# Attention logits on two 64-row halves of TensorE's array, one product per bank for mask and forget sums, and a sigmoid gate with one statistics pass for retention

## The chip, the cores and the metric

The kernel runs on one core of a Trainium2 chip. The metric is the device time of one execution in microseconds. Five engines work beside each other, each through its own list of instructions, and meet at semaphores: TensorE (PE in the profile, its weight loads PEld), VectorE (DVE), ScalarE (ACT), GpSimd (POOL) and SyncE (SP), which here issues nearly all transfers.

## What is computed

One layer for 256 tokens of width 1024: RMS norm, one input projection, four retention heads of 128 and eight forgetting-attention heads of 64, an output projection, then a mixture of 32 experts of which each token takes four. Cut to what the change touches:

```python
# retention, per head, o = (o_intra + o_inter)
mu = jnp.mean(o, axis=-1, keepdims=True)
var = jnp.mean(jnp.square(o - mu), axis=-1, keepdims=True)
o = (o - mu) * lax.rsqrt(var + GN_EPS)
o = o * jax.nn.silu(g.astype(jnp.float32))
# forgetting attention, F = cumsum log sigmoid(z_f + b_f)
logits = jnp.einsum('bhqd,bhkd->bhqk', q_i, kh) + F_i[..., None] - F[:, :, None, :]
logits = jnp.where(mask[None, None], logits, -jnp.inf)
p = jax.nn.softmax(logits, axis=-1)
# experts: h = xb @ w1[e] + b1[e]; y = clamped_swiglu(h) @ w2[e] + b2[e]
```

## The kernel before

The tokens form two tiles of 128 rows (t = 0 and 1). All weights pass through one ring in SBUF: six slots of 2 MB, which in the expert loop hold one expert (12 MB: four loads of first-layer rows, two of second-layer rows). The input projection passes its chunks through the first four slots, the output projection lies in the last two.

The order of TensorE's work is written out by hand. `project` multiplies one chunk of 512 columns for both tiles (32 records of float32 at L494). The order is: projections of fq, fk, rq, rk with the transposes of fq and fk between them, the attention logits (L543 to L555), the projection of fv, transposes of rq and rk, the projection of rv, transposes of the probabilities (pT), retention scores (L578, L579), the projection of rg (the gate), attention outputs (pv), retention outputs (ro, L613 to L616), the output projection (L622) with the transposes of the retention result between its chunks (`turn_retention`, L633), transposes of h, router logits, token routing, and the expert loop, 32 experts with all 64 slots (L744 first layer, L788 second, L722 the combine product that adds an expert's result to its tokens).

The logits of six groups go to one bank of PSUM each (`QK_GROUPS`: tile, first head, heads, keys). For each head there are three products: queries and keys in float32 (L552) over all 128 rows, where the keys lie in `fkTe` or `fkTo`, whose other 64 rows are zero; the causal mask through an identity in bfloat16 (L553); and the forget sums (L554), for which `augq` and `augk` have six rows for each head, three bfloat16 parts of F and three of ones. GpSimd copies these rows with six small transfers (L430, L433). ScalarE takes the exponentials, DVE maxima and sums.

The gate of retention: ScalarE takes exp(-g) and a copy of g for each tile, then DVE adds one, takes the reciprocal and multiplies (L1113 to L1115). Behind that DVE handles the retention outputs, tile by tile: statistics (L1121, L1124), an inverse root in six small steps with ScalarE's root among them (`inverse_roots`, L983 to L989), four scales (L1128), a product with the gate (L1132). `turn_retention(t)` waits for that product.

The biases of all experts (96 rows of 3072: the same 32 experts three times) are split into three bfloat16 parts by GpSimd (L444 to L460) with two transfers between.

`stay_awake` (L689) issues `WAKING` products of 128 columns that nobody reads (L692), once ahead of the routing and once behind it.

SyncE's queue (L394, L403) holds the loads of an expert's weights; each waits until TensorE has used what lies in its part of the ring.

## Time and profile before

| | |
|---|---|
| median of 3 runs | 1127.4 us (1125.88 to 1129.81) |
| profiled execution | 1125.61 us, its span 1123.7 us |
| TensorE busy | 1024.3 us (91%), granted clock 0.993 in the mean |
| DVE, ScalarE, GpSimd busy | 282.2, 171.2, 33.6 us |
| read from HBM | 426.35 MB |
| expert loop | from 185.6 us on |

Busy shares are means over the stages: the stretch up to 185 us and the expert loop have different limits, and they are read separately below. Times of rows count from the start of the span. A float32 matmul stands in two records, so x32 are 16 instructions.

### The profile page before, as it was taken

The numbers are of one execution on the slowest core, as the hardware profiler recorded it, in microseconds if no ns is written. First come the engines' busy times: TensorE is split into PE (matmuls) and PEld (weight loads), VectorE is DVE, ScalarE is ACT, GpSimd is POOL, SyncE is SP. The second block draws the span as 40 slices with busy tenths as digits, with TensorE's granted clock in tenths as the row PEclk, the third lists the DMA queues.
The fourth block names the chain that finished last, engine by engine and source line by source line (L and its number), as shares of the span: only waits on it lengthen the run. The fifth ranks groups of instructions, "written<-read, shape, count | busy, mean of one in ns | idle before, by whom it ended". The sixth has DMA issues, their size and how long they took to land.

```text
span 1123.7 us, 14668 instructions
## 1 busy us (share of the span) xinstructions
PE 1024.3 (91%) x5968; PEld 399.3 (36%) x5968; DVE 282.2 (25%) x546; ACT 171.2 (15%) x295; POOL 33.6 (3%) x33
## 2 busy tenths in 40 slices
PE   8999988999999999999999999999999999999995
PEld 4455534333333333333333333333333333333331
DVE  3341455222222222222212222222222211111223
ACT  2231103111111111111111111101111111101111
POOL 1110330000000000000000000000000000000000
PEclk9999989999999999999999999999999999999998
DMA  9923544999999999999999999999999999999993
GB/s 344 356 86 98 195 156 159 405 430 428 428 429 428 429 429 429 429 426 429 429 429 429 429 428 428 429 429 429 429 428 427 429 429 429 428 428 429 428 429 152
DMA packets 40476, 428.01 MB, mean 381 GB/s; under 512 B 5968, under 2 KB 6288, under 8 KB 15664
## 3 DMA queue, kind: packets, MB, share of 16 engines
q1 hardware_dynamic: 39440, 425.12, 90.2%
q0 software_dynamic: 864, 2.65, 0.9%
q8 instruction: 9, 0.15, 0.1%
q10 hardware_dynamic: 160, 0.07, 0.0%
q14 instruction: 3, 0.02, 0.0%
HBM read 426.35 MB, written 1.05 MB: 380 GB/s over the span
## 4 chain that ended last, share of the span: by engine, by line
DMA 50%; PE 43%; DVE 4%; ACT 1%; issue 1%; SPq 0%; DVEq 0%; ACTq 0%
DMA ring<-in_w_exp_in 50%; PE psum L744 19%; PE psum L494 9%; PE psum L788 6%; PE psum L722 3%; PE psum L622 1%; PE psum L713 1%; PE psum L479 1%; PE psum L552 1%; ACT arena L816 1%; PE psum L775 1%; DVE arena L1114 1%; DVE arena L1256 1%; DVE arena L1252 1%; DVE arena L1250 1%
## 5 line engine op out<-in xcount | busy, mean ns | idle before, releaser
L744 PE MATMUL psum<-ring,arena 128*64 128x512 f32 x2048 | 470.7, 597 | 28.4 <-DMA ring<-in_w_exp_in 27.6
L744 PEld LDWEIGHTS psum<-ring,arena 128*64 128x64 f32 x2048 | 137.1, 136 | 308.3 <-issue 236.5
L788 PE MATMUL psum<-ring,arena 128*64 128x512 f32 x1024 | 226.8, 595 | 15.0 <-ACT arena L816 15.0
L1219 DVE TENSOR_TENSOR acc<-acc,psum 128x1024 f32<-128x1024 f32 x66 | 80.2, 1217 | 442.5 <-PE psum L722 442.5
L788 PEld LDWEIGHTS psum<-ring,arena 128*64 128x64 f32 x1024 | 70.7, 137 | 150.5 <-issue 127.9
L816 ACT ACTIVATE arena<-psum 128x512 f32<-128x512 f32 (+2 forms) x142 | 73.6, 543 | 300.3 <-PE psum L788 221.2
L944 ACT ACTIVATE arena<-arena 128x512 f32<-128x512 f32 x32 | 20.2, 630 | 516.1 <-DVE arena L1248 516.1
L494 PE MATMUL psum<-ring,arena 128*128 128x512 f32 x224 | 97.9, 595 | 0.0
L1248 DVE TENSOR_SCALAR arena<-psum 128x512 f32<-128x512 f32 x32 | 22.1, 692 | 280.0 <-PE psum L744 280.0
L722 PE MATMUL psum<-arena 64*128 64x512 f32 x264 | 74.2, 640 | 0.7 <-ACT arena L816 0.7
L494 PEld LDWEIGHTS psum<-ring,arena 128*128 128x128 f32 x224 | 42.2, 191 | 51.1 <-issue 50.9
L713 PEld LDWEIGHTS psum<-sel,arena 128*128 128x128 bf16 x1584 | 48.0, 98 | 27.2 <-issue 27.2
L713 PE MATMUL psum<-sel,arena 128*128 128x64 bf16 x1584 | 51.9, 193 | 1.1 <-issue 1.1
L775 PE MATMUL psum<-const,arena 128*128 128x128 f32 x128 | 23.9, 309 | 31.0 <-DVE arena L1256 31.0
L944 ACT ACT_TABLE_LOAD x32 | 41.1, 1283 | 0.6
L775 PEld LDWEIGHTS psum<-const,arena 128*128 128x128 f32 x128 | 17.8, 209 | 57.5 <-DVE arena L1256 57.5
L722 PEld LDWEIGHTS psum<-arena 64*128 64x128 f32 x264 | 20.0, 184 | 48.1 <-issue 46.5
L622 PE MATMUL psum<-ring,mixT 128*128 128x512 f32 x64 | 30.6, 633 | 0.0
L1250 DVE TENSOR_SCALAR arena<-psum 128x512 f32<-128x512 f32 x32 | 22.1, 691 | 5.3 <-PE psum L744 5.3
L1256 DVE TENSOR_TENSOR arena<-arena 128x512 f32<-128x512 f32 x32 | 22.1, 692 | 1.1
L1252 DVE SCALAR_TENSOR_TENSOR arena<-arena 128x512 f32<-128x512 f32 x32 | 22.1, 691 | 1.1
L761 PE MATMUL psum<-arena,sel_row 96*64 96x512 bf16 x128 | 19.3, 379 | 0.0
(185 smaller groups left out, 351.2 us busy)
## 6 DMA issues: line engine op xcount, KB each, us to landing
ring<-in_w_exp_in SPq DMA_DIRECT2D x128, 2048.0 KB, 25.1
ring<-in_w_exp_out SPq DMA_DIRECT2D x64, 2048.0 KB, 22.7
ring<-in_w_in SPq DMA_DIRECT2D x6, 2048.0 KB, 15.4
ring<-in_w_out SPq DMA_DIRECT2D x2, 2048.0 KB, 11.8
ring<-in_w_in SPq DMA_DIRECT2D x4, 512.0 KB, 7.1
const<-in_table SPq DMA_DIRECT2D x1, 1073.0 KB, 14.2
acc<-in_x SPq DMA_DIRECT2D x2, 512.0 KB, 3.9
out<-arena SPq DMA_DIRECT2D x4, 256.0 KB, 2.1
```

The lines of the kernel that those rows point to most:

```text
L494: ins = mm(bank(f"{name}{t}"), uT[:, k, t * P:(t + 1) * P], chunk_ap(name)[:, k, :], start=(k == 0), stop=(k == KC - 1))
L622: ins = mm(bank(f"out{2 * t + n}"), mixT[:, OUT_ORDER[j], t * P:(t + 1) * P], w2[:, j, n * NW:(n + 1) * NW], start=(j == 0), stop=(j == KC ...
L713: ins = mm(psum[:, XT, k * SLOTS:(k + 1) * SLOTS], u_parts[:, s, t, rows], sel[:, t, :], start=(n == 0), stop=(n == 5))
L722: ins = mm(psum[:, at + half, :], cab[rows, t, :], y[rows, :], start=True, stop=True)
L744: ins = mm(psum[half * 64:half * 64 + 64, H0 + n, :], xT[:, k, :], w1[:, k, cols], start=(k == 0), stop=(k == KC - 1))
L775: ins = nc.tensor.transpose(psum[:, AT, j * P:(j + 1) * P], act[:, j:NW:W2_ROWS], ident)
L788: ins = mm(psum[half * 64:half * 64 + 64, Y, :], lhs, w2[:, k, half * NW:(half + 1) * NW], start=False, stop=(k == KC - 1))
L816: return act_i(o, i, ACT.Copy, scale=scale)
L944: act_i(sg, gm, ACT.Sigmoid, scale=ALPHA).then_inc(sg_ready, 1)
L1219: v.tensor_tensor(acc[:, t, :], acc[:, t, :], psum[:, at:at + 2, :].rearrange("p b n -> p (b n)"), ALU.add).then_inc(comb_added, 1)
L1250: v.tensor_scalar(lc, psum[:, H1, :], LIMIT, -LIMIT, ALU.min, ALU.max).then_inc(lc_ready, 1)
L1252: v.scalar_tensor_tensor(out=lg, in0=lc, scalar=1.0, in1=gm, op0=ALU.add, op1=ALU.mult) \
```

## The change

Logits: the keys lie in one tile, and each head's product takes only its 64 rows, even heads the lower half, odd heads the upper. A group now holds every second head, so that an even and an odd group are filled alternately into two banks. The mask is added for a whole bank in one product, with the mask repeated for every head of the bank, and the forget sums too: `augq` has one set of rows for all heads (96 rows, of which 48 are used), and `augk` has the rows of a head only in that head's block of columns and zero elsewhere. GpSimd makes `augk` as a product of `augv` with a new table `own_head`, behind the six transfers.

Retention: ScalarE takes a sigmoid, DVE multiplies projection, inverse root and sigmoid in one instruction for each tile; statistics, aggregates and roots of both tiles are taken together, and the scales follow. Biases: the first part is the upper half of each float32 word, read as it lies; ScalarE copies two parts, DVE does two subtractions, and GpSimd's share and the two transfers go. `WAKING` goes from 40 to 24. Two zero fills of `fkTe` and `fkTo` and `minus_root` go too.

```diff
+SPLIT = 3
+AUG = 3 * EXPERTS
...
-WAKING = 40
+WAKING = 24
...
+    put("own_head", np.tile(np.eye(FOX_HEADS), (2 * SPLIT, 1)).astype(np.float32))
...
-    + [("rg0", "act"), ("rg1", "act"), ("pv0", "act"), ("pv1", "act")]
+    + [("rg0", "dve"), ("rg1", "dve"), ("pv0", "act"), ("pv1", "act")]
...
-QK_GROUPS = [(0, 0, 4, P), (0, 4, 4, P)] + [(1, 2 * j, 2, SEQ) for j in range(4)]
+QK_GROUPS = [(0, 0, 4, P), (0, 1, 4, P), (1, 0, 2, SEQ), (1, 1, 2, SEQ), (1, 4, 2, SEQ), (1, 5, 2, SEQ)]
...
+        bias_top = bias.bitcast(BF16).rearrange("p (n two) -> p n two", two=2)[:, :, 1]
+        bias_rows = area("bias_rows").bitcast(BF16)
...
-            nc.gpsimd.memset(augq[0:6, :, :], 1.0).then_inc(aug_zero, 1)
-            nc.gpsimd.memset(augk[0:6, :, :], 1.0).then_inc(aug_zero, 1)
+            nc.gpsimd.memset(augq[0:AUG, :], 1.0).then_inc(aug_zero, 1)
+            nc.gpsimd.memset(augv[0:AUG, :], 1.0).then_inc(aug_zero, 1)
...
-            for s in range(3):
-                pool.dma_start(augq[3 + s:4 + s, :, :], z_parts[:, s, :]).then_inc(aug_in, 16)
+            for s in range(SPLIT):
+                rows = slice((SPLIT + s) * FOX_HEADS, (SPLIT + s + 1) * FOX_HEADS)
+                pool.dma_start(augq[rows, :], z_parts[:, s, :]).then_inc(aug_in, 16)
             pool.wait_ge(neg_f, 1)
-            for s in range(3):
-                pool.dma_start(augk[s:s + 1, :, :], z_parts[:, 3 + s, :]).then_inc(aug_in, 16)
+            for s in range(SPLIT):
+                rows = slice(s * FOX_HEADS, (s + 1) * FOX_HEADS)
+                pool.dma_start(augv[rows, :], z_parts[:, SPLIT + s, :]).then_inc(aug_in, 16)
+            pool.wait_ge(aug_in, 16 * 2 * SPLIT)
+            pool.wait_ge(tables_in, 16)
+            shape = [AUG, FOX_HEADS, SEQ]
+            nc.gpsimd.tensor_tensor(augk[0:AUG, :, :], augv[0:AUG, :].rearrange("p (a t) -> p a t", a=1).to_broadcast(shape),
+                                    own_head[0:AUG, :].rearrange("p (h a) -> p h a", a=1).to_broadcast(shape), ALU.mult) \
+                .then_inc(augk_ready, 1)
...
-            n = 3 * EXPERTS
-            pool.wait_ge(bias_in, 16 * 6)
-            pool.wait_ge(psum_full, full("rs3"))
-            nc.gpsimd.tensor_copy(bias_part[0:n, :], bias[0:n, :]).then_inc(pool_done, 1)
-            pool.wait_ge(pool_done, 1)
-            nc.gpsimd.tensor_tensor(bias_rest[0:n, :], bias[0:n, :], bias_part[0:n, :], ALU.subtract).then_inc(pool_done, 1)
             pool.wait_ge(psum_full, full("rg1"))
             pool.dma_start(area("g_ffn"), norm_ffn_g[0:1, :].to_broadcast([P, DM])).then_inc(gains_in, 16)
             pool.dma_start(area("g_final"), norm_final_g.rearrange("(a d) -> a d", a=1).to_broadcast([P, DM])) \
                 .then_inc(gains_in, 16)
             pool.wait_ge(psum_full, full("pv1"))
-            pool.wait_ge(pool_done, 2)
-            nc.gpsimd.memset(y, 0.0).then_inc(pool_done, 1)
-            pool.wait_ge(pool_done, 3)
-            pool.dma_start(bias_rows[0:EXPERTS, :], bias_part[0:EXPERTS, :]).then_inc(row_moved, 16)
-            pool.wait_ge(row_moved, 16)
-            nc.gpsimd.tensor_copy(bias_part[0:n, :], bias_rest[0:n, :]).then_inc(pool_done, 1)
-            pool.wait_ge(pool_done, 4)
-            pool.dma_start(bias_rows[EXPERTS:2 * EXPERTS, :], bias_part[EXPERTS:2 * EXPERTS, :]).then_inc(row_moved, 16)
-            nc.gpsimd.tensor_tensor(bias_rows[2 * EXPERTS:n, :], bias_rest[2 * EXPERTS:n, :],
-                                    bias_part[2 * EXPERTS:n, :], ALU.subtract).then_inc(rows_ready, 1)
-
-            pool.wait_ge(rows_ready, 1)
+            nc.gpsimd.memset(y, 0.0).then_inc(y_zero, 1)
...
-            pe.wait_ge(fkz, 2)
-            pe.wait_ge(aug_in, 16 * 6)
+            pe.wait_ge(aug_in, 16 * 2 * SPLIT)
+            pe.wait_ge(augk_ready, 1)
             pe.wait_ge(halves_ready, 2)
-            for g, (t, h0, nh, keys) in enumerate(QK_GROUPS):
-                free_bank(pe, f"qk{g}")
-                tile = bank(f"qk{g}").rearrange("p (h s) -> p h s", h=nh)
+            for g in range(0, len(QK_GROUPS), 2):
+                t, _, nh, keys = QK_GROUPS[g]
+                q = slice(t * P, (t + 1) * P)
+                for parity in range(2):
+                    free_bank(pe, f"qk{g + parity}")
+                tiles = [bank(f"qk{g + parity}").rearrange("p (h s) -> p h s", h=nh) for parity in range(2)]
                 for j in range(nh):
-                    h = h0 + j
-                    kT = fkTo if h % 2 else fkTe
-                    q = slice(t * P, (t + 1) * P)
-                    mm(tile[:, j, :], fqT[:, h // 2, q], kT[:, h // 2, 0:keys], start=True, stop=False)
-                    mm(tile[:, j, q], ident_h[:, :], causal_h[:, :], start=False, stop=False, skip_group_check=True)
-                    ins = mm(tile[:, j, :], augq[0:6, h, q], augk[0:6, h, 0:keys], start=False, stop=True)
-                ins.then_inc(psum_full, 1)
+                    for parity in range(2):
+                        pair = QK_GROUPS[g][1] // 2 + j
+                        rows = slice(parity * FOX_D, (parity + 1) * FOX_D)
+                        mm(tiles[parity][:, j, :], fqT[rows, pair, q], fkT[rows, pair, 0:keys],
+                           start=(j == 0), stop=True, skip_group_check=(j > 0))
+                for parity in range(2):
+                    mm(tiles[parity][:, :, q], ident_h[:, :],
+                       causal_h[:, :].rearrange("p (a s) -> p a s", a=1).to_broadcast([P, nh, P]),
+                       start=False, stop=True, skip_group_check=True)
+                for parity in range(2):
+                    heads = heads_at(QK_GROUPS[g + parity])
+                    mm(tiles[parity], augq[0:AUG, q], augk[0:AUG, heads, 0:keys],
+                       start=False, stop=True, skip_group_check=True).then_inc(psum_full, 1)
...
-                copy(fkTe[0:FOX_D, :, cols], four(f"fkT{t}")[0:FOX_D, :, :])
-                copy(fkTo[FOX_D:P, :, cols], four(f"fkT{t}")[FOX_D:P, :, :]).then_inc(freed["act"], 1)
+                copy(fkT[:, :, cols], four(f"fkT{t}")).then_inc(freed["act"], 1)
...
+            eng.wait_ge(bias_in, 16 * 6)
+            copy(bias_rows[0:EXPERTS, :], bias_top[0:EXPERTS, :]).then_inc(bias_top_copied, 1)
             for t in range(TT):
                 read(f"rkT{t}", rkT[:, :, t * P:(t + 1) * P], four(f"rkT{t}"))
+            eng.wait_ge(bias_less_top, 1)
+            copy(bias_rows[EXPERTS:2 * EXPERTS, :], bias_top[EXPERTS:2 * EXPERTS, :]).then_inc(rows_ready, 1)
...
-                act_i(eg[:, t, :], bank(f"rg{t}"), ACT.Exp, scale=minus_root[:, t:t + 1])
-                copy(rg[:, t, :], bank(f"rg{t}"), scale=inv_root[:, t:t + 1]).then_inc(freed["act"], 1)
+                act_i(eg[:, t, :], bank(f"rg{t}"), ACT.Sigmoid, scale=inv_root[:, t:t + 1]).then_inc(silu_ready, 1)
             for g in range(2):
                 read(f"pv{g}", mixT[:, 4 + 2 * g:6 + 2 * g, :], bank(f"pv{g}").rearrange("p (j t) -> p j t", j=2))
-            for t in range(TT):
-                square_roots(1 + t)
+            square_roots(RET_ROOTS)
...
+            n = 3 * EXPERTS
+            dve.wait_ge(bias_in, 16 * 6)
+            dve.wait_ge(bias_top_copied, 1)
+            v.tensor_tensor(bias[0:n, :], bias[0:n, :], bias_top[0:n, :], ALU.subtract).then_inc(bias_less_top, 1)
+            dve.wait_ge(bias_less_top, 1)
+            last = slice(2 * EXPERTS, n)
+            v.tensor_tensor(bias_rows[last, :], bias[last, :], bias_top[last, :], ALU.subtract).then_inc(rows_ready, 1)
...
-            dve.wait_ge(freed["act"], drained("rg1"))
-            then(v.tensor_scalar(area("eg"), area("eg"), 1.0, None, ALU.add))
-            then(v.reciprocal(area("eg"), area("eg")))
-            then(v.tensor_tensor(area("rg"), area("rg"), area("eg"), ALU.mult))
+            for t in range(TT):
+                dve.wait_ge(psum_full, full(f"rg{t}"))
+                dve.wait_ge(silu_ready, t + 1)
+                v.scalar_tensor_tensor(out=rg[:, t, :], in0=bank(f"rg{t}"), scalar=inv_root[:, t:t + 1], in1=eg[:, t, :],
+                                       op0=ALU.mult, op1=ALU.mult).then_inc(freed["dve"], 1)
+
+            def heads_of(name):
+                return bank(name).rearrange("p (h d) -> p h d", h=RET_HEADS)
 
             for t in range(TT):
                 dve.wait_ge(psum_full, full(f"ro{t}"))
-                tile = bank(f"ro{t}").rearrange("p (h d) -> p h d", h=RET_HEADS)
                 for h in range(RET_HEADS):
-                    ins = v.bn_stats(stats[:, h, :], tile[:, h, :])
-                then(ins)
+                    ins = v.bn_stats(stats[:, t * RET_HEADS + h, :], heads_of(f"ro{t}")[:, h, :])
+            then(ins)
+            for n in range(TT * RET_HEADS):
+                ins = v.bn_aggr(mv[:, n, :], stats[:, n, :])
+            then(ins)
+            inverse_roots(RET_ROOTS, mv[:, :, 1], 1.0, GN_EPS)
+            for t in range(TT):
                 for h in range(RET_HEADS):
-                    ins = v.bn_aggr(mv[:, h, :], stats[:, h, :])
-                then(ins)
-                inverse_roots(1 + t, mv[:, :, 1], 1.0, GN_EPS)
-                for h in range(RET_HEADS):
-                    ins = v.tensor_scalar(on[:, t, h * P:(h + 1) * P], tile[:, h, :], mv[:, h, 0:1],
-                                          inv_root[:, ROOT_COLS[1 + t].start + h:ROOT_COLS[1 + t].start + h + 1], ALU.subtract, ALU.mult)
+                    n = t * RET_HEADS + h
+                    col = ROOT_COLS[RET_ROOTS].start + n
+                    ins = v.tensor_scalar(on[:, t, h * P:(h + 1) * P], heads_of(f"ro{t}")[:, h, :], mv[:, n, 0:1],
+                                          inv_root[:, col:col + 1], ALU.subtract, ALU.mult)
                 ins.then_inc(freed["dve"], 1)
                 dve.wait_ge(freed["dve"], drained(f"ro{t}"))
                 v.tensor_tensor(on[:, t, :], on[:, t, :], rg[:, t, :], ALU.mult).then_inc(ron_ready, 1)
```

## Rows read from the trace of the kernel before

**Rows 1.** The page, part 4: the chain that ended last, by engine.

```profile
DMA 50%; PE 43%; DVE 4%; ACT 1%; issue 1%; SPq 0%; DVEq 0%; ACTq 0%
```

**Rows 2.** Timeline of SyncE's queue: start us, us, queue, line, issue; 180 us on.

```profile
189.44 13.94 SPq L394 DMA_DIRECT2D ring<-in_w_exp_in  x4
210.38 3.82 SPq L403 DMA_DIRECT2D ring<-in_w_exp_out  x2
...
497.51 15.40 SPq L394 DMA_DIRECT2D ring<-in_w_exp_in  x4
...
1055.44 15.40 SPq L394 DMA_DIRECT2D ring<-in_w_exp_in  x4
```

**Rows 3.** TensorE's waits, 50:186 us: us in total, times, longest.

```profile
PE psum L479 <- DVE arena L1132: 5.6, 1, 5.6
PE psum L713 <- issue: 1.1, 1, 1.1
```

**Rows 4.** Timeline of TensorE over the logits: start us, us, engine, line, operation.

```profile
68.13 0.38 PE L552 MATMUL psum<-arena 128*128 128x128 f32 x2
...
68.66 0.49 PE L552 MATMUL psum<-arena 128*128 128x128 f32 x2
68.98 0.22 PE L553 MATMUL psum<-causal_h,ident_h 128*128 128x128 bf16 x1
...
80.24 14.00 PE L494 MATMUL psum<-ring,arena 128*128 128x512 f32 x32
```

**Rows 5.** Timeline of TensorE behind the logits; last, from the page, L722's weight loads.

```profile
112.83 0.60 PE L578 MATMUL psum<-arena 128*128 128x256 f32 x2
113.27 0.38 PE L579 MATMUL psum<-arena 128*128 128x128 f32 x2
...
134.21 10.47 PE L622 MATMUL psum<-ring,mixT 128*128 128x512 f32 x24
144.65 0.66 PE L479 MATMUL psum<-const,arena 128*128 128x128 f32 x4
...
154.35 1.12 PE L479 MATMUL psum<-const,arena 128*128 128x128 f32 x4 [5.62 <-DVE arena L1132]
155.26 12.71 PE L622 MATMUL psum<-ring,mixT 128*128 128x512 f32 x24
...
177.41 2.40 PE L692 MATMUL psum<-before_h,ident_h 128*128 128x128 bf16 x40
...
190.91 1.13 PE L722 MATMUL psum<-arena 64*128 64x512 f32 x4
...
L722 PEld LDWEIGHTS psum<-arena 64*128 64x128 f32 x264 | 20.0, 184 | 48.1 <-issue 46.5
```

**Rows 6.** Timeline of GpSimd, 40:190 us; last, from the page, its small transfers.

```profile
47.59 1.54 POOL L433 DMA_DIRECT2D arena<-arena  x3
...
117.93 6.00 POOL L446 TENSOR_TENSOR arena<-arena 96x3072 f32<-96x3072 f32 x1
...
144.90 6.00 POOL L460 TENSOR_TENSOR arena<-arena 32x3072 bf16<-32x3072 f32 x1
...
arena<-arena POOLq DMA_DIRECT2D x6, 4.0 KB, 4.9
```

**Rows 7.** Timeline of DVE over the retention result, 130:150 us.

```profile
130.76 6.55 DVE L1114 RECIPROCAL arena<-arena 128x1024 f32<-128x1024 f32 x1
137.35 1.22 DVE L1115 TENSOR_TENSOR arena<-arena 128x1024 f32<-128x1024 f32 x1
138.61 0.89 DVE L1121 BATCH_NORM_STATS2 stats<-psum 128x6 f32<-128x128 f32 x4
...
142.81 1.79 DVE L1132 TENSOR_TENSOR arena<-arena 128x512 f32<-128x512 f32 x1
...
145.84 5.08 DVE L983 TENSOR_SCALAR root_of<-mv 128x4 f32<-128x4 f32 x1
```

**Rows 8.** Stretches: busy us (instructions) of each engine, granted clock, DMA share, GB/s.

```profile
154.35:156.00 1.65, 1.65 (x5) 1.25 (x6) 0.00 (x0) 0.49 (x1) 0.00 (x0) 0.50 0.72 308
...
160.00:162.00 2.00, 2.00 (x6) 0.95 (x5) 0.00 (x0) 0.00 (x0) 0.00 (x0) 1.00 0.00 0
```

More of the change, by code:

```diff
@@ L239, in build @@
         rq, rk, rv, rg, eg, on = (area(n, TT, NW) for n in ("rq", "rk", "rv", "rg", "eg", "on"))
-        fqT, fkTe, fkTo = (area(n, 4, SEQ) for n in ("fqT", "fkTe", "fkTo"))
+        fqT, fkT = (area(n, 4, SEQ) for n in ("fqT", "fkT"))
         rqT, rkT = (area(n, RET_HEADS, SEQ) for n in ("rqT", "rkT"))
@@ L243, in build @@
         rsc = area("rsc", RET_HEADS, 384)
-        augq, augk = (area(n).bitcast(BF16).rearrange("p (h t) -> p h t", h=FOX_HEADS) for n in ("augq", "augk"))
+        augq, augv = area("augq").bitcast(BF16), area("augv").bitcast(BF16)
+        augk = area("augk").bitcast(BF16).rearrange("p (h t) -> p h t", h=FOX_HEADS)
         zwork = area("zwork", 7, SEQ)
@@ L255, in build @@
         u_parts = area("u_parts").bitcast(BF16).rearrange("p (s t d) -> p s t d", s=3, t=TT)
-        bias, bias_rest = area("bias"), area("bias_rest")
-        bias_rows, bias_part = area("bias_rows").bitcast(BF16), area("bias_part").bitcast(BF16)
+        bias = area("bias")
+        bias_top = bias.bitcast(BF16).rearrange("p (n two) -> p n two", two=2)[:, :, 1]
+        bias_rows = area("bias_rows").bitcast(BF16)
         xT = area("xT", KC, SLOTS)
@@ L315, in build, with heads_at @@
         w_out_dram = w_out[0].rearrange("(k p) n -> p k n", p=P)
+        def heads_at(group):
+            _, first, n, _ = group
+            return slice(first, first + 2 * n - 1, 2)
         def bank(name):
@@ L730, in one_round @@
                 pe.wait_ge(routed, 1)
-                pe.wait_ge(rows_ready, 1)
-                pe.wait_ge(row_moved, 32)
+                pe.wait_ge(bias_top_copied, 1)
+                pe.wait_ge(rows_ready, 2)
                 with pe.Fori(0, EXPERTS) as e:
@@ L847, in _ @@
             square_roots(0)
[L849 removed]
+            eng.wait_ge(xroot_ready, 1)
             for t in range(TT):
@@ L911, in _ @@
             square_h(0)
-            square_roots(3)
+            square_roots(H_ROOTS)
             read_hT("hT00")
@@ L919, in _ @@
             read_hT("hT10")
-            square_roots(4)
+            square_roots(H_ROOTS + 1)
             read_hT("hT11")
@@ L1084, in _, with of_token_tile @@
                             ALU.mult).then_inc(w_rt_ready, 1)
+            def of_token_tile(columns, t):
+                return columns[:, t * FOX_HEADS:(t + 1) * FOX_HEADS]
             for g, (t, h0, nh, keys) in enumerate(QK_GROUPS):
                 dve.wait_ge(psum_full, full(f"qk{g}"))
-                col = t * FOX_HEADS + h0
-                v.tensor_reduce(negmax[:, col:col + nh], bank(f"qk{g}").rearrange("p (h s) -> p h s", h=nh),
+                v.tensor_reduce(of_token_tile(negmax, t)[:, heads_at(QK_GROUPS[g])], bank(f"qk{g}").rearrange("p (h s) -> p h s", h=nh),
                                 AX.X, ALU.max, negate=True).then_inc(max_ready, 1)
@@ L1093, in _ @@
                 dve.wait_ge(freed["act"], drained(f"qk{g}"))
-                col = t * FOX_HEADS + h0
-                base = (0 if t == 0 else TT * NW) + h0 * keys
-                tile = p_w[:, base:base + nh * keys].rearrange("p (h s) -> p h s", h=nh)
-                then(v.reciprocal(rsum_p[:, col:col + nh], psum_p[:, col:col + nh]))
-                scale = rsum_p[:, col:col + nh].rearrange("p (h a) -> p h a", a=1).to_broadcast([P, nh, keys])
+                heads = heads_at(QK_GROUPS[g])
+                base = 0 if t == 0 else TT * NW
+                tile = p_w[:, base:base + FOX_HEADS * keys].rearrange("p (h s) -> p h s", h=FOX_HEADS)[:, heads, :]
+                then(v.reciprocal(of_token_tile(rsum_p, t)[:, heads], of_token_tile(psum_p, t)[:, heads]))
+                scale = of_token_tile(rsum_p, t)[:, heads].rearrange("p (h a) -> p h a", a=1).to_broadcast([P, nh, keys])
                 v.tensor_tensor(tile, tile, scale, ALU.mult).then_inc(p_norm, 1)
```

48 lines of the change are left out of this document (23 added, 25 removed).

## The prediction

> **What bounds the kernel now.** I read the chain of work that ended last first: half of it is the transfer of expert weights, 43% TensorE [rows 1]. That average hides two stages, so the second view is the weight queue of SyncE over time [rows 2]. The expert loop issues its first refill at 189.44 us. The first eleven experts follow each other every 28.0 us ((497.51 - 189.44) / 11), the nineteen after them every 29.37 us ((1055.44 - 497.51) / 19): at first TensorE sets the pace, then the stream of 12 MB for each expert does. The refills can't begin before TensorE has used the first rows of expert 0, because all of the ring is full of expert 0 by then. From the second-layer release at 210.38 us on, the queue always has work. So the end is a fixed distance behind TensorE's arrival in the loop: a microsecond gained anywhere ahead of it on TensorE's path is a microsecond of the total, and nothing gained inside the loop is asked of this change.
>
> The third view is who made TensorE wait between 50 and 186 us [rows 3]: one wait of 5.6 us for the retention output (L1132), one of 1.1 us ahead of the first gather, the rest small. Everything else up to there is TensorE working through its own order. What can be won is thus (a) TensorE's own work ahead of the loop and (b) that one wait.
>
> **Part 1: attention logits (L543 to L555).** The section runs from 68.13 to 80.24 us, 12.1 us, without a wait [rows 4]. It holds 16 float32 products of in all 8x128 + 8x256 = 3072 key columns, 16 mask products (2048 columns of bfloat16) and 16 products for the forget sums (3072 columns of bfloat16). The float32 rate is 0.44 us for 256 columns, 1.72 ns each, as in the retention scores [rows 5]; 3072 columns are 5.3 us. Bfloat16 runs at 2.40 us for 40 x 128 columns, 0.47 ns each [rows 5]; 5120 columns are 2.4 us. The remaining 4.4 us are changes of kind: a float32 product of 128 columns takes 0.32 us to the next instruction here [rows 4] where 128 columns at 1.72 ns are 0.22, so about 0.1 us for each of the 48 short instructions.
>
> After the change the bfloat16 columns are the same 5120, 2.4 us, but in 12 instructions. With three changes of kind for each of three pairs of banks, 9 x 0.1 = 0.9 us. The float32 products each take 64 rows of the array, an even head on one half and an odd head on the other, into different banks. The nearest row is the combine product (L722), four records for two 512-column products on the two row halves: 1.13 us, where one after the other they would be 2 x 512 x 1.72 ns = 1.76 us [rows 5]. So halves do overlap; two at once would be 0.88, and 0.25 is entry. Bounds for the 3072 columns: 2.6 us (full overlap) and 5.3 us (none). I take 2.6 plus 0.25 once for each of the three runs of pairs, less what is counted as change of kind already, 2.8. New section 2.4 + 0.9 + 2.8 = 6.1 us: **6.0 us gained**, bounds 3.5 and 6.2.
>
> A rule of the Trainium skill speaks against the full overlap: on the page "TensorE: Matmul & The Clock Gate", section "LDWEIGHTS (loading the stationary operand)", a weight load costs by its columns, not by its rows, so two 64-row loads cost what two whole ones do. The row that bears on it is the load of L722, 184 ns for 64x128 [rows 5]. Its result is a rival below.
>
> **Part 2: key rows made on GpSimd.** A product of 96 x 2048 values is new on GpSimd, and TensorE waits for it ahead of all logits, with everything behind them. Its inputs arrive by the same six small transfers as before, issued by 47.59 + 1.54 = 49.1 us and landing 4.9 us later [rows 6], so at 54.0. The nearest price is the subtraction of 96 x 3072 on the same engine, 6.00 us [rows 6]: 4.0 us for 2048 columns, done at 58. Between free and twice that (both operands are repeated views) it is done by 62; TensorE comes at 68.1, so 0 us, with 10 us of cover. If DVE is blocked meanwhile, it is in the rotation of rq, which nobody needs before 68 either.
>
> **Part 3: gate by sigmoid, one statistics pass.** Before, DVE adds one, takes a reciprocal of 1024 columns, 6.55 us, and multiplies, 1.22 us [rows 7]; only then come the statistics of tile 0, and the second tile waits for all of the first. On top, two GpSimd instructions of the bias split lie beside it: DVE's one small scale at 145.84 takes 5.08 us, ending just as the 6.00 us subtraction on GpSimd does (144.90 to 150.90), and the last product of tile 0 takes 1.79 us [rows 6, 7]. Afterwards the gate costs DVE two passes over one bank, of which both can end before the retention outputs are full, and GpSimd has nothing to do there.
>
> When would the outputs be ready? They are full where the output projection begins, 134.21 us now [rows 5], 128.2 after part 1. The whole chain of one tile, its root with it, took from 138.61 to 142.81 + 1.79 = 144.60, 6.0 us, the slow product included [rows 7]. With four more statistics and eight aggregates in front of it (0.89 us for four statistics, aggregates less) tile 0 is ready by 128.2 + 6.0 + 1.3 = 135.5, tile 1, which needs only four scales and a product more, by 138.0 at the latest. TensorE asks for tile 0 after 24 records of 10.44 us (134.21 to 144.65 [rows 5]), at 138.6, and for tile 1 after four transposes and 8 more records, at 142.6. Margin 3.1 and 4.6 us: **the wait of 5.6 us goes**, and nothing takes its place. What is late next is TensorE itself.
>
> **Part 4: the slow clock behind that wait.** After 5.6 us without work TensorE's granted clock is 0.50 (1.2 GHz) in 154.35 to 156.00, and 1.00 again (2.4 GHz) by 160.00 to 162.00 [rows 8]. Two groups of 24 records of the same float32 products show the price: 12.71 us from 155.26 against 10.47 us from 134.21 [rows 5], 2.25 us, and 0.45 us is half of the 0.91 us that the four transposes ahead of them took (154.35 to 155.26). Without the wait the clock has no reason to fall: **2.7 us gained**.
>
> **Part 5: the bias split moves to ScalarE and DVE.** DVE subtracts 96 x 3072 twice; the nearest row is 1.22 us for 1024 columns [rows 7], so 3.7 us each, with GpSimd's 6.00 us as the upper bound. ScalarE copies 3072 columns twice, which I price alike. The longest path is copy, subtraction, copy: 11 us, or 18 us at the upper bounds; DVE's second subtraction runs beside the second copy. It starts behind the read of fv, whose projection ends at 80.24 + 14.00 = 94.2 us [rows 4], 88.2 after part 1. Queued behind these instructions are the reads of rkT and rv on ScalarE and of pT on DVE, and who waits for those is the retention scores, 112.83 us now [rows 5], 106.8 then. So 18.6 us are free for 11 us of work; at the upper bound the reads of rv free a bank about 1 us late. I take 0, bound -1. GpSimd's two transfers and its wait on them vanish with their cover.
>
> **Part 6: waking.** The two runs of 40 dummy products (2.40 us [rows 5]) become 24, 1.44 us. The first ended as the picked experts arrived, the second 1.1 us before the gather [rows 3]; neither end was waited for, so nothing is gained, and TensorE now idles about 1 us and 2 us there. That costs nothing if the clock holds. Bound: one more slow stretch, 2.7 us.
>
> **Sum.** 6.0 + 5.6 + 2.7 = 14.3 us, from the profiled execution's 1125.6 us: 1111.3. The median of the runs before is 1.8 us above that execution, their lowest 0.3; I take 0.7: **1112.0 us**.
>
> **Rivals.** *The halves don't overlap, or their weight loads bind.* With none of the overlap, part 1 gives 3.5 us; if only the 128-key pairs are bound by sixteen loads of 184 ns, 2.9 us instead of 0.9, it gives about 4. For: many short loads. Against: L722. 1112.0 + 2.3 = 1114.3. By the skill's rule the time would be this one. *The clock falls in the routing stretch.* Only 24 dummy products, then 2 us idle, one slow stretch of 2.7 us at the loop's entrance: 1114.7. For: a fall did follow an idle time of 5.6 us. Against: 2 us is far shorter, with work either side. *The retention wait stays.* If something adds over 4.7 us to DVE's chain, as a GpSimd instruction did before, wait and slow clock return: up to 1112.0 + 8.3 = 1120.3. Against: GpSimd is idle then. *Slower than before:* the product on GpSimd. From 54.0 us it has 14.1 us until TensorE stands waiting, and each microsecond beyond is a microsecond of the total; past 14.1 + 14.3 = 28.4 us, seven times the price from the row, the kernel is slower. At 35 us it would be 1112.0 + 20.9 = 1132.9, also for the DVE work it blocks. The only thing for it is that a repeated view on GpSimd stands in no row.
>
> **How the numbers follow.** Forecast 0.64 (own range 1109 to 1113.5), no overlap or load-bound 0.14, clock 0.12, wait stays 0.04, slower 0.02; 0.04 are left for a gain beyond the bounds. The range 1107.5 to 1117.5 takes in the first three with the spread of the runs. A difference under 0.3% is no change that can be measured; faster by more than that has 0.96, same 0.02, slower 0.02.
>
> **What would show it.** Logits section about 6 us long and nothing waited for at its head; no wait of TensorE behind L1132's successor and clock 1.00 from there to the loop; output projection one run of records; first refill at about 175.1 instead of 189.44; and the spacing of 29.37 us unchanged. If the refill comes earlier and the total doesn't follow one to one, the reading of the bound is wrong.

## The result, and the profile after

The changed kernel takes 1111.24 us (median of 4 runs, 1111.21 to 1111.85) against 1127.34 us for the kernel before; the ratio is 0.9861, 95% interval 0.9847 to 0.9874. The profiled execution took 1111.21 us, 14.4 us less than the one before; its span is 1109.4 us, 14.3 us less. The forecast was 1112.0 us, and 14.3 us against the profiled execution.

The granted clock, 0.993 in the mean before, is 0.997 now. SyncE's queue, the lines that answer to [rows 2]:

```profile
174.43 13.94 SPq L406 DMA_DIRECT2D ring<-in_w_exp_in  x4
195.38 3.82 SPq L415 DMA_DIRECT2D ring<-in_w_exp_out  x2
...
483.18 15.40 SPq L406 DMA_DIRECT2D ring<-in_w_exp_in  x4
...
1041.15 15.40 SPq L406 DMA_DIRECT2D ring<-in_w_exp_in  x4
```

The first refill comes 15.0 us earlier, the last group of first-layer loads 14.3 us earlier (1055.44 - 1041.15). The spacing of the last nineteen experts is (1041.15 - 483.18) / 19 = 29.37 us, as before.

TensorE's waits between 0 and 175 us; before, the first line from 50 us on was 5.6 us behind L1132 [rows 3]:

```profile
PE psum L504 <- DMA g_rows<-in_norm_mix_g: 5.0, 1, 5.0
PE psum L726 <- DVE arena L1319: 1.9, 1, 1.9
PE psum L678 <- ACT arena L829: 0.9, 2, 0.7
PE psum L712 <- DVE picked L1203: 0.8, 1, 0.8
```

No wait for the retention result is left. The timeline of TensorE shows why the section of the logits (from [rows 4], 68.13 to 80.24) is short and what stands where the wait and the slow stretch stood [rows 5]:

```profile
68.41 1.16 PE L559 MATMUL psum<-arena 64*128 64x128 f32 x16
69.50 0.61 PE L562 MATMUL psum<-causal_h,ident_h 128*128 128x512 bf16 x2
69.94 0.60 PE L567 MATMUL psum<-arena 96*128 96x512 bf16 x2
70.47 1.14 PE L559 MATMUL psum<-arena 64*128 64x256 f32 x8
71.54 0.39 PE L562 MATMUL psum<-causal_h,ident_h 128*128 128x256 bf16 x2
...
74.02 13.90 PE L498 MATMUL psum<-ring,arena 128*128 128x512 f32 x32
...
127.89 10.47 PE L635 MATMUL psum<-ring,mixT 128*128 128x512 f32 x24
138.19 0.60 PE L483 MATMUL psum<-const,arena 128*128 128x128 f32 x4
138.63 3.60 PE L635 MATMUL psum<-ring,mixT 128*128 128x512 f32 x8
142.07 0.60 PE L483 MATMUL psum<-const,arena 128*128 128x128 f32 x4
142.50 10.46 PE L635 MATMUL psum<-ring,mixT 128*128 128x512 f32 x24
```

The logits take 5.61 us (68.41 to 74.02) instead of 12.11. The output projection runs through, and its second group of 24 records takes 10.46 us, not 12.71. The granted clock is 1.00 behind it (the stretch's line, laid out as in [rows 8]):

```profile
148.70:154.00 5.30, 5.30 (x19) 2.73 (x19) 3.40 (x9) 1.91 (x5) 0.00 (x0) 1.00 0.05 22
```

DVE in the same stretch, to set beside [rows 7]: statistics, root, scales and the product of both tiles end at 133.3 and 135.3 us.

```profile
123.21 0.75 DVE L1137 SCALAR_TENSOR_TENSOR arena<-psum,inv_root,arena 128x512 f32<-128x512 f32 x1 [6.12 <-ACT arena L908]
126.31 0.89 DVE L1146 BATCH_NORM_STATS2 stats<-psum 128x6 f32<-128x128 f32 x4 [2.35 <-PE psum L626]
...
132.60 0.69 DVE L1160 TENSOR_TENSOR arena<-arena 128x512 f32<-128x512 f32 x1
...
134.61 0.69 DVE L1160 TENSOR_TENSOR arena<-arena 128x512 f32<-128x512 f32 x1
```

### The profile page after: what moved, and what is told of

It is laid out like the page before. It is cut to its first block, busy times and chain, and to the rows that moved or that the text cites. A ratio compares the mean times of both kernels' runs of the same rounds, so it can differ in the third digit from the quotient of the medians.

```text
span 1109.4 us, 14549 instructions
## 1 busy us (share of the span) xinstructions
PE 1013.4 (91%) x5916; PEld 392.5 (35%) x5916; DVE 274.0 (25%) x538; ACT 174.7 (16%) x293; POOL 15.7 (1%) x28
## 3 DMA queue, kind: packets, MB, share of 16 engines
q0 software_dynamic: 768, 2.25, 0.8%
## 4 chain that ended last, share of the span: by engine, by line
DMA 51%; PE 44%; DVE 3%; ACT 1%; issue 1%; SPq 0%; DVEq 0%; ACTq 0%
DMA ring<-in_w_exp_in 50%; PE psum L757 19%; PE psum L498 9%; PE psum L801 6%; PE psum L735 3%; PE psum L635 2%; PE psum L726 1%; PE psum L483 1%; ACT arena L829 1%; PE psum L788 1%; DVE arena L1277 1%; DVE arena L1283 1%; DVE arena L1279 1%; PE psum L774 0%; DMA g_rows<-in_norm_mix_g 0%
## 5 line engine op out<-in xcount | busy, mean ns | idle before, releaser
L829 ACT ACTIVATE arena<-psum 128x512 f32<-128x512 f32 (+1 forms) x140 | 72.3, 542 | 299.7 <-PE psum L801 221.2
```

Source lines behind the costliest of these rows:

```text
L829: return act_i(o, i, ACT.Copy, scale=scale)
```

## The experiments

The theory under test: the end follows TensorE's arrival in the expert loop; the arrival is earlier by the shorter logits (in which the two halves of the array overlap), by the lost wait, and by the clock that no longer falls. The twelve runs undo or exaggerate one piece each, but for one of the changed kernel itself and two of a further edit. Two readings of the lost wait were open, and they come first: whether the reciprocal in the gate or GpSimd's work beside DVE had made it.

Executions differ in their first microseconds and in the stream, so the trace is read over a stretch that leaves both out: from the head of the logits to the first refill. It is 121.31 us before (189.44 - 68.13), 106.02 in the changed kernel (174.43 - 68.41) and 106.03 in its second run.

### The old gate alone, the old bias split alone

Edit of the first (the gate and the per-tile loop of the kernel before, otherwise the changed kernel):

```diff
-                act_i(eg[:, t, :], bank(f"rg{t}"), ACT.Sigmoid, scale=inv_root[:, t:t + 1]).then_inc(silu_ready, 1)
+                act_i(eg[:, t, :], bank(f"rg{t}"), ACT.Exp, scale=minus_root[:, t:t + 1])
+                copy(rg[:, t, :], bank(f"rg{t}"), scale=inv_root[:, t:t + 1]).then_inc(freed["act"], 1)
...
+            then(v.tensor_scalar(area("eg"), area("eg"), 1.0, None, ALU.add))
+            then(v.reciprocal(area("eg"), area("eg")))
+            then(v.tensor_tensor(area("rg"), area("rg"), area("eg"), ALU.mult))
```

> The changed kernel with the old retention gate and the old per-tile statistics (exp, copy, add one, reciprocal of 1024 columns, product; then tile by tile), all else changed. Theory A (either cure is enough): DVE's gate starts when ScalarE has copied rg, about 123.7 us, ends 8.5 us later at 132.3, and with no GpSimd work beside it each tile takes 4.9 us, so the tiles are ready at 137.2 and 142.1; TensorE asks at 138.2 and 142.1. Total within 0.5 us of the changed kernel's 1111.2. Theory B (the reciprocal made the wait): the wait of 5.6 us returns with its slow stretch, 1119 us.

Measured 1110.89 us (ratio to before 0.9862, 0.9845 to 0.9879). Timeline of DVE of this kernel:

```profile
124.97 6.55 DVE L1140 RECIPROCAL arena<-arena 128x1024 f32<-128x1024 f32 x1
131.55 1.22 DVE L1141 TENSOR_TENSOR arena<-arena 128x1024 f32<-128x1024 f32 x1
...
141.81 0.69 DVE L1158 TENSOR_TENSOR arena<-arena 128x512 f32<-128x512 f32 x1
```

The second tile is ready at 142.50 us, and TensorE's transposes for it start at 142.59, without a wait:

```profile
142.59 0.62 PE L484 MATMUL psum<-const,arena 128*128 128x128 f32 x4
```

The cover is used up to 0.1 us, but it suffices; from the head of the logits to the first refill it is 106.04 us. Theory A.

Edit of the second (GpSimd's split of the kernel before, with its two transfers; the memory areas of the bias as before):

```diff
-            copy(bias_rows[0:EXPERTS, :], bias_top[0:EXPERTS, :]).then_inc(bias_top_copied, 1)
...
-            v.tensor_tensor(bias[0:n, :], bias[0:n, :], bias_top[0:n, :], ALU.subtract).then_inc(bias_less_top, 1)
...
+            nc.gpsimd.tensor_copy(bias_part[0:n, :], bias_rest[0:n, :]).then_inc(pool_done, 1)
+            pool.wait_ge(pool_done, 4)
+            pool.dma_start(bias_rows[EXPERTS:2 * EXPERTS, :], bias_part[EXPERTS:2 * EXPERTS, :]).then_inc(row_moved, 16)
+            nc.gpsimd.tensor_tensor(bias_rows[2 * EXPERTS:n, :], bias_rest[2 * EXPERTS:n, :],
+                                    bias_part[2 * EXPERTS:n, :], ALU.subtract).then_inc(rows_ready, 1)
```

> The changed kernel with the bias split back on GpSimd, with its two transfers, the new gate kept. Theory A: the late GpSimd cast and subtraction lie at about 135 and 138.5 us, after DVE's retention chain is over (135.3 us), and block nobody on the path: 1111.2 us, within 0.5. Theory B (GpSimd is what blocked DVE, whatever the gate): DVE is stopped again for some 5 us and TensorE waits up to 5 us: 1114 to 1119 us.

Measured 1111.33 us (0.9867, 0.985 to 0.9884). Timeline of GpSimd of this kernel:

```profile
135.18 2.79 POOL L477 CAST arena<-arena 96x3072 bf16<-96x3072 f32 x1 [8.53 <-DMA arena<-arena]
...
138.82 6.00 POOL L480 TENSOR_TENSOR arena<-arena 32x3072 bf16<-32x3072 f32 x1
```

The cast starts when DVE's last retention product (134.68, 0.69 us) is all but over, and DVE's next work is at 148.87. From the head of the logits to the first refill it is 106.02 us. Theory A again. Taking away either cause removes the whole wait of 5.6 us, so it needed both: a slow gate that pushed DVE's chain late, and GpSimd's work that then met it. Half of what the change does for the retention is redundant in time. A kernel with both put back beside the new logits was not run; how the two meet is read from the trace of the kernel before, where DVE's small scale (145.84, 5.08 us) ends at 150.92, with GpSimd's subtraction (150.90).

### The old logits

```diff
-                        mm(tiles[parity][:, j, :], fqT[rows, pair, q], fkT[rows, pair, 0:keys],
-                           start=(j == 0), stop=True, skip_group_check=(j > 0))
+                    mm(tile[:, j, :], fqT[:, h // 2, q], kT[:, h // 2, 0:keys], start=True, stop=False)
+                    mm(tile[:, j, q], ident_h[:, :], causal_h[:, :], start=False, stop=False, skip_group_check=True)
+                    ins = mm(tile[:, j, :], augq[0:6, h, q], augk[0:6, h, 0:keys], start=False, stop=True)
```

> The changed kernel with the old logits: 128-row products on zero-filled keys, mask and forget sums for each head, no product on GpSimd. Theory A: the logits take 12.1 us instead of 5.6 and everything behind them moves by 6.5 us: 1117.7 us. Rival: what stands behind the logits (DVE maxima, ScalarE) had become late, so less than 6.5 comes back, about 1115.

Measured 1117.74 us (0.9919, 0.9902 to 0.9935), 6.5 us above the changed kernel; the logits take 12.11 us again (68.64 to 80.75), and the first refill comes at 181.31 us:

```profile
181.31 13.94 SPq L406 DMA_DIRECT2D ring<-in_w_exp_in  x4
```

From the head of the logits it is 112.67 us, 6.65 more than in the changed kernel. Everything behind the logits moved with them: theory A.

### Do the halves overlap?

```diff
-                for j in range(nh):
-                    for parity in range(2):
+                for parity in range(2):
+                    for j in range(nh):
```

> The changed kernel with the 64-row products of one half issued all before those of the other half, so that neighbours share their half of the array. Theory A (halves overlap): the three float32 runs, 3.2 us in all now, take the serial 5.3 us of 3072 columns, +2.1 us in all: 1113.3 us. Theory B (no overlap is in play, the gain is only that zero rows are gone and fewer short instructions): no change. Theory C (in one half weight loads can't hide either): more than +3 us.

Measured 1112.67 us (0.9875, 0.9859 to 0.9892). That is 1.1 to 1.4 us above the changed kernel's runs (1111.59 and 1111.24). From the head of the logits to the first refill it is 106.57 us, so the edit itself cost 0.55 us; the rest of the difference is not shown to come from it. The section shows where the 0.55 us lie:

```profile
69.65 1.71 PE L559 MATMUL psum<-arena 64*128 64x128 f32 x16
71.29 0.61 PE L562 MATMUL psum<-causal_h,ident_h 128*128 128x512 bf16 x2
...
72.26 1.14 PE L559 MATMUL psum<-arena 64*128 64x256 f32 x8
73.33 0.39 PE L562 MATMUL psum<-causal_h,ident_h 128*128 128x256 bf16 x2
```

With four products of each half in a row the run takes 1.64 us instead of 1.09; with two of each half it takes 1.07 as before. None of the three theories said this: order mattered only in the run with four products of each half. Those are also the shorter ones (128 columns, not 256), and their weight loads spread out with them, over 1.52 us instead of 0.97; whether the products or their loads wait there is not shown. The overlap itself was tested by the next edit, which leaves most products of the upper half out:

```diff
+                        if parity and j:
+                            continue
```

> The changed kernel without most float32 products of the odd heads: of each bank's odd products only the first stays, so the upper half of the array does 1 of 4 products (tile 0) and 1 of 2 (tile 1), and the output is not the layer's. Read from the trace are only the three float32 runs of the logits, 1.09, 1.07 and 1.07 us in the changed kernel. Theory A (halves run beside each other, the run lasts as long as its longer half): they stay at 1.0 to 1.1 us. Theory B (64-row products are merely cheaper and run one after the other): 5/8 and 3/4 of the time, 0.7 and 0.8 us.

Timeline of TensorE of this kernel:

```profile
68.49 1.16 PE L561 MATMUL psum<-arena 64*128 64x128 f32 x10
69.58 0.61 PE L564 MATMUL psum<-causal_h,ident_h 128*128 128x512 bf16 x2
...
70.55 1.13 PE L561 MATMUL psum<-arena 64*128 64x256 f32 x6
71.61 0.39 PE L564 MATMUL psum<-causal_h,ident_h 128*128 128x256 bf16 x2
```

The runs last 1.09 and 1.06 us with 10 and 6 records as they do with 16 and 8: what the upper half does is free. Theory A, the halves overlap. Beside the run above this says that a product of one half needs no neighbour of the other half right beside it: two products away was near enough, four was not. Nothing else was tried.

### The clock

The kernel before, with dummy products in the place of the wait (and, ahead of the output projection, the two waits that they need):

```diff
+            pe.wait_ge(halves_ready, 4)
+            free_bank(pe, "rT1")
...
             ins.then_inc(w2_used, 1)
+            for _ in range(90):
+                mm(bank("rT1")[:, 0:P], ident_h[:, :], before_h[:, :], start=True, stop=True)
             turn_retention(1)
```

> The kernel before with 90 dummy bfloat16 products of 128 columns (5.4 us) put just ahead of the second transposes of the retention result, so that TensorE works through its wait. Theory A (idling lowers the clock): granted clock stays 1.00 and 2.7 us are gained, span 1121.0 us against 1123.7. Rival (the slow stretch has another cause): clock 0.50 there again and no gain.

Two stretches of this kernel, and the records behind the transposes:

```profile
156.00:158.00 2.00, 2.00 (x6) 0.80 (x6) 0.00 (x0) 0.60 (x1) 0.00 (x0) 1.00 0.23 98
158.00:160.00 2.00, 2.00 (x6) 0.91 (x5) 0.00 (x0) 0.00 (x0) 0.00 (x0) 1.00 0.03 8
```

```profile
149.53 5.19 PE L647 MATMUL psum<-before_h,ident_h 128*128 128x128 bf16 x90
155.32 0.66 PE L479 MATMUL psum<-const,arena 128*128 128x128 f32 x4 [0.60 <-DVE arena L1136]
155.81 10.46 PE L622 MATMUL psum<-ring,mixT 128*128 128x512 f32 x24
```

The granted clock stays 1.00 (2.4 GHz) where it was 0.50 [rows 8], and 24 records take 10.46 us instead of 12.71. From the start of the output projection (135.03, from 134.21 before) to the first refill (187.75, from 189.44) it is 52.7 us instead of 55.2: 2.5 us. The total shows less: 1124.59 us (ten executions, from 1122.14 to 1131.54) beside 1126.64 for the kernel before, ratio 0.9989 (0.9968 to 1.001), which can't be told from no change. In the profiled execution the stream behind the first refill happened to be 1.1 us longer than in that of the kernel before (867.1 against 866.0 us), and the start 0.8 us later. The slow stretch's cause is settled by the trace; its share of the total is not resolved by this run.

The changed kernel without dummy products in the routing stretch (`WAKING` 24 to 0):

> The changed kernel without any dummy products in the routing stretch. TensorE then idles 2.3 us ahead of the routing products and 3.4 us behind them. Theory A (such idle times are too short to lower the clock): clock 1.00, 1111.2 us. Theory B: the clock falls ahead of the gather or in expert 0 and one slow stretch is paid, +1 to +3 us: 1112.5 to 1114.

Measured 1114.14 us (0.9888, 0.9872 to 0.9905): 2.6 to 2.9 us slower. Its stretches and TensorE's timeline:

```profile
160.00:162.00 2.00, 1.05 (x18) 0.45 (x10) 1.83 (x6) 0.71 (x2) 0.00 (x0) 0.94 0.93 393
162.00:164.50 2.50, 0.30 (x5) 0.22 (x5) 2.33 (x9) 1.06 (x1) 0.00 (x0) 0.50 0.78 334
...
176.00:178.00 2.00, 2.00 (x12) 0.57 (x8) 0.00 (x0) 0.00 (x0) 0.00 (x0) 1.00 0.31 66
```

```profile
167.42 2.72 PE L726 MATMUL psum<-sel,arena 128*128 128x64 bf16 x48 [3.25 <-DVE arena L1319]
170.91 7.59 PE L757 MATMUL psum<-ring,arena 128*64 128x512 f32 x24 [0.77 <-ACT arena L829]
```

Gather and first records of expert 0 took 1.56 and 5.37 us in the changed kernel: 3.4 us lost, and from the head of the logits to the first refill it is 109.41 us. The fall came just before 162 us, at the very start of an idle time of 2.2 us, in a stretch where TensorE had small pieces of work with gaps of up to 0.70 us. Theory B. So the dummy products do earn their place, and 24 do what 40 did: from the start of the first waking run to the first refill it was 12.03 us with 40 (177.41 to 189.44) and is 12.02 with 24 (162.41 to 174.43), at clock 1.00 in both.

### One to one with the end, and the slower rival

```diff
             stay_awake()
+            for _ in range(116):
+                mm(bank("part1")[:, 0:P], ident_h[:, :], before_h[:, :], start=True, stop=True)
```

> The changed kernel with 116 more dummy products (6.9 us) behind the second waking run, of which 1.95 us fall into idle time: TensorE enters the expert loop 4.9 us later. Theory A (the stream's end follows TensorE's arrival one to one): 1116.1 us. Rival (the stream has slack): less than 4 us more.

The gather begins at 173.34 us and the first refill is issued at 179.50:

```profile
179.50 13.94 SPq L406 DMA_DIRECT2D ring<-in_w_exp_in  x4
```

From the start of the first waking run (163.10) to the first refill it is 16.40 us; in the changed kernel's second run, further down, it is 12.03 (162.81 to 174.84). The arrival is 4.4 us later, 0.5 less than expected, because the 116 products took 6.48 us and not 6.9. The total is 1115.45 us (0.9898, 0.9882 to 0.9915), 3.9 above the second run's 1111.59 and 4.2 above 1111.24. By its own words the rival (less than 4 us more) is not excluded by these medians; it was drawn for a delay of 4.9 us, though, and the trace shows no slack taken up: from the first refill to the end of the span it is 935.2 us, against 933.9 and 935.0 in the changed kernel's two runs. Theory A.

GpSimd's product for the key rows done five times:

```diff
+            for n in range(5):
+                if n:
+                    pool.wait_ge(augk_ready, n)
...
-            pe.wait_ge(augk_ready, 1)
+            pe.wait_ge(augk_ready, 5)
```

> The changed kernel with GpSimd's product for the key rows done five times over, one after the other (3.6 us each and some 0.3 us between): it ends at about 72.8 us, TensorE comes at 68.4. Theory A (cover of 11 us, then one to one): TensorE waits 4.4 us and the total is 1115.6 us, or 2.7 more where the clock falls. Rival (DVE, which shares time with GpSimd here, is held up too and becomes the later one): more than 8 us.

Timelines of GpSimd, TensorE and DVE of this kernel and a stretch with its granted clock, in this order:

```profile
53.27 18.98 POOL L454 TENSOR_TENSOR arena<-arena,const 96x2048 bf16<-96x2048 bf16 x5 [4.25 <-DMA arena<-arena]
```

```profile
72.56 2.08 PE L562 MATMUL psum<-arena 64*128 64x128 f32 x16 [4.39 <-issue]
74.57 1.04 PE L565 MATMUL psum<-causal_h,ident_h 128*128 128x512 bf16 x2
```

```profile
61.41 1.66 DVE L1080 SCALAR_TENSOR_TENSOR arena<-psum,inv_root,const 128x256 f32<-128x256 f32 x4 [4.00 <-PE psum L501]
63.11 2.00 DVE L1088 TENSOR_TENSOR arena<-arena 128x512 f32<-128x512 f32 x1
...
69.97 2.83 DVE L1088 TENSOR_TENSOR arena<-arena 128x512 f32<-128x512 f32 x1
```

```profile
74.00:76.00 2.00, 2.00 (x10) 0.78 (x8) 0.00 (x0) 0.00 (x0) 0.00 (x0) 0.50 0.00 0
```

TensorE waits 4.39 us, and behind that the clock is at 0.50 and the logits take 7.94 us (72.56 to 80.50) instead of 5.61: 6.7 us lost in the trace. The total is 1116.56 us (0.9907, 0.9891 to 0.9924), 5.0 to 5.3 above the changed kernel and between theory A's two figures (1115.6, and 1118.3 with the slow clock); why the medians show 1.4 us less than the trace stays open. DVE's instruction with one operand in PSUM keeps its 1.66 us while GpSimd works. The one with both in SBUF goes from 0.69 to 2.00 and 2.83 us, and the last of them ends at 72.80, 0.55 us behind GpSimd's last product (72.25). Neither became the later one. What the slower rival says, that GpSimd's product can make TensorE wait, is shown; its cover is (68.4 - 57.2) 11.2 us, the product itself took 3.60 us.

### A version beyond both

The longest wait left ahead of the loop is the one of 1.9 us before the first gather, for the last part of `u` (L1319). The gather can begin with the parts that are ready:

```diff
-                for k in range(KC):
-                    n = 0
-                    for s in range(3):
-                        for t in range(TT):
+                n = 0
+                for s in range(3):
+                    if first and s == 1:
+                        pe.wait_ge(parts_ready, 3)
+                    for t in range(TT):
+                        if first and s == 2:
+                            pe.wait_ge((split_done, split_last)[t], 1)
+                        for k in range(KC):
```

> The changed kernel once more, for comparison on the same chip: 1111.2 us.

> The changed kernel with the first gather ordered by part instead of by block of rows, so that TensorE works through the parts that are ready (at about 167 us) while the last part is still being subtracted (168.2 us). The last two parts of six, 0.26 us each, are left behind that. Theory A: the gather ends about 1.3 us earlier and so does the kernel, 1109.9 us. Rival (the change of order inside the loop costs what the first gather gains, or the end doesn't follow): 1111.2 us or more.

> The kernel with the first gather ordered by part a second time. From the start of the first waking run to the first refill the changed kernel took 12.03 us and this one 10.94 in its first run. Theory A: 10.9 us again and a median near 1110.5 us once more executions are drawn. Rival: the median stays at the changed kernel's 1111.2 to 1111.6 us, because what is gained lies under the spread of the execution's start and of the stream.

The changed kernel took 1111.59 us here (0.9873, 0.9857 to 0.989), the edited one 1111.58 (0.9875, 0.9858 to 0.9893) and, in the second run, 1110.64 (0.9858, 0.9839 to 0.9878). Timeline of TensorE of the second run:

```profile
162.90 1.50 PE L706 MATMUL psum<-before_h,ident_h 128*128 128x128 bf16 x24
...
167.40 1.73 PE L731 MATMUL psum<-sel,arena 128*128 128x64 bf16 x48 [0.58 <-ACT arena L834]
170.00 5.37 PE L762 MATMUL psum<-ring,arena 128*64 128x512 f32 x24 [0.88 <-ACT arena L834]
```

From the first waking run to the first refill it is 10.93 us (173.83 - 162.90) both times, against 12.03 (162.81 to 174.84) in the changed kernel: 1.1 us gained in the trace, 0.2 less than expected. In the total it is inconclusive. The reason can be read from the same traces. In the first run of the edit the first transposes waited 0.62 us for the second half of x, and everything stood 1.1 us later before the edit came into play. And the stream, from first refill to the last group of first-layer loads, took 865.4 us in the one run and 867.5 in the other.

## Why the prediction was right, and where its steps were off

**The bound** was read rightly. First refill and end moved together within the spread of the stream: 15.0 us at the refill, 14.3 at the last loads. The missing 0.7 us is no effect of the change that these runs could show. The same stretch took 866.0 us before, 866.7 after, 865.6 in the changed kernel's second run, and 865.4 to 867.5 over all twelve experiments, whatever was edited ahead of it. The DMA share shows why it is fixed: it is 1.00 at 427 to 431 GB/s from the second refill on, also where the experts still follow each other at TensorE's 27.8 us.

**The size** was partly luck. From the head of the logits to the first refill 15.3 us were gained, 1.0 more than the forecast: 0.5 in the logits, the rest in small pieces around the wait. The start of the execution gave back 0.3 us and the stream 0.7, and so the spans differ by 14.3 us, the number forecast.

**Part 1** gained 6.5 us, forecast 6.0, just outside its upper bound of 6.2. The mis-sized term is the changes of kind: 0.9 us were put down for nine, taken from single instructions of the old section. Now the two bfloat16 runs of the first pair of banks take 0.97 us for 2048 columns, which at 0.47 ns each are 0.96: behind a long instruction a change of kind costs next to nothing. In the old section the 0.1 us was right: from start to start its sixteen float32 products took 6.77 us and the 32 bfloat16 ones 5.34, which is 0.09 us each above the columns' price. The float32 runs, forecast at 2.8 us, took 1.09 + 1.07 + 1.07 = 3.2; entry costs 0.2 us each. The rival in which the weight loads bind fell: the 128-key run has sixteen loads of 186 ns, 3.0 us by their sum, and lasts 1.09 us; the loads overlap each other and take 0.97 us from the first start to the last end. The rule of the Trainium skill on "TensorE: Matmul & The Clock Gate", section "LDWEIGHTS (loading the stationary operand)", agrees in the cost of one load, as 64 rows take 186 ns here and 128 rows 188 to 192; but about three loads are under way at a time, so their sum did not set the time.

**Part 2** held: 3.60 us against 4.0, no wait, DVE's rotation held up in one instruction (2.09 us instead of 0.69). Its rival's price of one microsecond for each microsecond of waiting was too low: 4.39 us of waiting cost 6.7 us in the trace, as the clock fell behind it.

**Part 3** gave the right time for incomplete reasons. The wait went, both tiles were ready before TensorE asked (133.3 and 135.3 us, asked for at 138.2 and 142.1). But its text counts on the new gate and the empty GpSimd together, and the two undoings show that each alone suffices. Its rival, that a GpSimd instruction beside DVE could bring the wait back, was tried with the old split and did not: with the new gate DVE's chain ends at 135.37 us, 0.2 us behind the start of GpSimd's cast.

**Part 4** held to the tenth: 12.71 - 10.46 = 2.25 us in the projection and 0.91 - 0.43 = 0.48 in the transposes. **Part 5** cost nothing: DVE's subtractions took 3.35 us each, ScalarE's copies 2.75, and copy, subtraction and copy ended at 97.5 us, 8.3 us ahead of the scores. **Part 6** held; no dummy products at all would have cost 2.6 to 2.9 us, and numbers between 0 and 24 were not tried.

The time of 1112.0 us contained 0.7 us for the difference of a profiled execution to the median. In the changed kernel that difference is 0.03 us, so the number is 0.8 too high. For the same reason the medians differ by 16.1 us and the profiled executions by 14.4: the kernel before happened to be profiled near its fastest, 1.7 us below its median.

## What to carry to other kernels

Find the one event from which the rest of the kernel is a fixed length, here the first refill of the ring, and count every edit in microseconds of that event; a total that moves by less than the spread of the stream behind it (here 2 us) says less than the trace up to the event. When a wait has two causes in a row, undo them one at a time before paying for both cures. Where small operands leave half of the array empty, put the two halves' work close together (here into different banks; one bank was not tried), and merge the short instructions of a bank. By the sums above the float32 columns went from 5.3 us, their serial price, to 3.2, and the other 4.4 of the 6.5 us are the short instructions and the changes of kind that the merging took away; no run has the one without the other.

## What the runs showed of the hardware

- Two 64-row halves overlap for float32 even when their products are not neighbours: two of one half, then two of the other (256 columns each) took 1.07 us, the same as alternating; four and four (128 columns each) took 1.64 instead of 1.09. That order mattered only there was not expected.
- The granted clock fell (to 0.50, 1.2 GHz) without any idle time above 0.70 us before it, in a stretch of small pieces, when no dummy products followed. With 24 of them, 1.44 us of work, it held.
- A DVE instruction with both inputs in SBUF stands still until the GpSimd instruction beside it is over: the product that alone takes 0.69 us ended 0.54 to 0.55 us behind GpSimd's in the changed kernel (57.76, GpSimd's at 57.22), in the one with five products (72.80 and 72.25) and in the one before (144.60 and 144.05). What it loses is the rest of GpSimd's instruction, so a long one costs most. A small scale with one input in SBUF was held too (5.08 us, to 150.92, GpSimd's subtraction to 150.90 [rows 6, 7]), the aggregates just ahead of it were not (145.43, 0.38 us, beside the same subtraction); an instruction with one of its inputs in PSUM was not (1.66 us in both). The Trainium skill, "GPSIMD Engine Reference", section "1. Specifications", names contention of the two engines for DVE instructions in a 2-port mode or with two SBUF inputs; the traces agree for the two inputs, with these numbers. Whether the small scale ran in a 2-port mode no run here shows.
- Every execution places its start differently: among kernels that are the same up to there, the first projection began between 8.4 and 9.6 us, depending on the waits for x, and the logits between 67.55 and 69.95 us. What moved them by the other microsecond is not shown.
